# A hybrid decoder step: the Conformer's convolution on VectorE alone, and the triangular inverse by products with the unmasked matrix

**Trace summary.** One profiled execution on the slowest core, in us unless ns is written; L12 is line 12 of the kernel. 1 busy time (PEld: TensorE's weight loads), 2 busy tenths in 40 slices (PEclk: granted clock), 3 DMA queues, 4 the chain that ended last, 5 costly groups with the idle time before them and its releaser, 6 DMA issues.

```text
span 1679.5 us, 17385 instructions
## 1 busy us (share of the span) xinstructions
PE 1433.5 (85%) x6783; PEld 789.6 (47%) x6783; DVE 649.4 (39%) x1420; ACT 277.3 (17%) x589; POOL 175.2 (10%) x140
## 2 busy tenths in 40 slices
PE   5999995884989985999998988886699888888886
PEld 3888875753877564333333333332233332232332
DVE  2461669969933915234333121121112121121214
ACT  1321420131123011111111111110011111111111
POOL 1000028427103500000000000000000000000000
PEclk8999997897896996899999999997699999999999
DMA  9443221153142095799999999998899999999994
GB/s 397 186 148 142 112 100 51 49 201 153 51 172 79 0 377 205 319 419 427 428 427 427 427 427 427 428 428 356 333 428 428 427 428 426 427 428 425 428 428 178
DMA packets 39998, 510.02 MB, mean 304 GB/s; under 512 B 5640, under 2 KB 6152, under 8 KB 9968
## 3 DMA queue, kind: packets, MB, share of 16 engines
q1 hardware_dynamic: 37232, 499.20, 71.5%
q0 software_dynamic: 2384, 8.65, 1.3%
q10 hardware_dynamic: 304, 1.08, 0.2%
HBM read 500.47 MB, written 8.45 MB: 303 GB/s over the span
## 4 chain that ended last, share of the span: by engine, by line
PE 46%; DMA 33%; DVE 15%; issue 4%; ACT 1%; SPq 0%; POOL 0%; POOLq 0%; DVEq 0%; ACTq 0%
DMA ring<-experts_dram 19%; PE ps L424 14%; PE ps L718 13%; PE ps L726 8%; DVE cvT L1207 7%; DMA work<-experts_dram 6%; DMA spare<-experts_dram 4%; PE ps L704 2%; DMA ring<-mix_dram 1%; PE ps L611 1%; DMA Xg<-h2rows_dram,slot_row 1%; PE ps L732 1%; DVE kT L1319 1%; PE ps L713 1%; PE ps L688 1%
## 5 line engine op out<-in xcount | busy, mean ns | idle before, releaser
L718 PE MATMUL ps<-ring,XT 128*64 128x512 f32 x1056 | 250.4, 619 | 39.1 <-DMA ring<-experts_dram 36.9
L424 PE MATMUL ps<-hT,ring 128*128 128x264 f32 x1024 | 238.7, 393 | 0.0
L1516 DVE TENSOR_TENSOR hT<-ps,btab 128x256 f32<-128x256 f32 x64 | 27.2, 425 | 494.5 <-PE ps L732 494.3
L424 PEld LDWEIGHTS ps<-hT,ring 128*128 128x128 f32 x1024 | 198.4, 195 | 34.1 <-issue 0.5
L718 PEld LDWEIGHTS ps<-ring,XT 128*64 128x64 f32 x1056 | 74.9, 141 | 199.9 <-issue 143.7
L718 PE MATMUL ps<-spare,XT 128*64 128x512 f32 x544 | 124.1, 597 | 21.1 <-DMA spare<-experts_dram 21.1
L1207 DVE SCALAR_TENSOR_TENSOR cvT<-uP,pv,cvT 128x256 f32<-128x256 f32 x180 | 139.5, 846 | 0.0
L718 PE MATMUL ps<-work,XT 128*64 128x512 f32 x512 | 118.6, 605 | 17.9 <-DMA work<-experts_dram 17.9
L1451 DVE TENSOR_TENSOR yacc<-yacc,ps 128x264 f32<-128x264 f32 x128 | 55.0, 430 | 177.5 <-PE ps L704 176.4
L726 PE MATMUL ps<-ring,AT 128*64 128x512 f32 x512 | 116.9, 599 | 0.2
L1659 POOL DMA_INDIRECT Xg<-h2rows_dram,slot_row x16 | 16.0, 998 | 697.6 <-DVE yacc L1451 504.0
(11 more groups left out here) (358 smaller groups left out, 1598.2 us busy)
## 6 DMA issues: line engine op xcount, KB each, us to landing
ring<-experts_dram SPq DMA_DIRECT2D x98, 2048.0 KB, 34.7
spare<-experts_dram SPq DMA_DIRECT2D x50, 2048.0 KB, 34.6
work<-experts_dram SPq DMA_DIRECT2D x50, 2048.0 KB, 35.3
ring<-mix_dram SPq DMA_DIRECT2D x32, 2048.0 KB, 7.8
work<-sdn_dram SPq DMA_DIRECT2D x1, 4096.0 KB, 13.2
s_sample_dram<-work SPq DMA_DIRECT2D x1, 4096.0 KB, 12.1
hT<-xT_dram SPq DMA_DIRECT2D x1, 1056.0 KB, 9.9
qT<-xT_dram SPq DMA_DIRECT2D x1, 1056.0 KB, 14.3
```

The costliest lines, as they stand in the source:

```text
L424: mm = pe.matmul(ps[:, n % 2, 0:cols], ring[:, j % RING, k, (n % CPB) * P:(n % CPB + 1) * P], rhs[:, k, 0:cols], start=(k == 0), stop=(k = ...
L718: mm = pe.matmul(ps[CAP * h:CAP * (h + 1), j, :], x, w[:, h * UW + (k % 4) * 512:h * UW + (k % 4 + 1) * 512], start=(k == 0), stop=(k == K ...
L1516: dve.tensor_tensor(glu, both[:, :, 0, :], bias(0), ALU.add).then_inc(chain, 1)
```

**Timings so far.**

| what | value |
|---|---|
| median of 3 runs | 1677.58 us (1673.55 to 1678.08) |
| the profiled execution, its time / its span | 1681.34 us / 1679.5 us |
| busy over the span: TensorE, VectorE, ScalarE, GpSimd | 85%, 39%, 17%, 10% |
| inverse, first chunk, levels 0 to 6 | 247.8 to 340.8 us |
| between the inverses | 340.8 to 371.3 us |
| inverse, second chunk, levels 0 to 6 | 371.3 to 460.0 us |
| chain that ended last, whole span | TensorE 46%, DMA 33%, VectorE 15% |

**Reference program.**

```python
def causal_dwconv(x_ext, w):                      # Conformer: width 31, 1024 channels
    return lax.conv_general_dilated(x_ext, w[:, None, :].astype(x_ext.dtype), window_strides=(1,),
                                    padding='VALID', dimension_numbers=('NWC', 'WIO', 'NWC'),
                                    feature_group_count=x_ext.shape[-1])

def gated_delta_chunked(q, k, v, g, beta, s0):
    ...
    kk = jnp.einsum('nbhid,nbhjd->nbhij', kc * bc[..., None], kc) * decay
    a_mat = jnp.where(idx[:, None] > idx[None, :], kk, 0.0) + jnp.eye(CHUNK, dtype=jnp.float32)
    rhs = jnp.concatenate([vc * bc[..., None], kc * (bc * jnp.exp(gc))[..., None]], axis=-1)
    sol = lax.linalg.triangular_solve(a_mat, rhs, left_side=True, lower=True, unit_diagonal=True)
    ...

    u_val, u_gate = jnp.split(glu, 2, axis=-1)
    u = u_val * jax.nn.sigmoid(u_gate)
    u_ext = jnp.concatenate([buf_glu.astype(u.dtype), u], axis=1)
    cv = causal_dwconv(u_ext, w_dw_conv) + b_dw_conv
```

**Patch.** GpSimd no longer does taps; VectorE does all eight channel blocks, in two rounds of four blocks, 18 taps per level. GpSimd masks the matrix for level 0 alone. From level 1 on, z is the product with the unmasked matrix (bA), copied by ScalarE with its sign turned; the products m then hold wanted and unwanted blocks, and VectorE puts the wanted ones in place with a predicated copy, with the level's mask (lower blocks) for the inverse and the turned mask (upper blocks) for its transpose. The turned masks are a new input, loaded into two tiles early on.

```diff
--- before.py
+++ after.py
@@ -136,7 +136,9 @@
         dcv = sb("dcv", [P, KD, NDE])
         kq = sb("kq", [P, H, NDE, 2])
         bc8 = sb("bc8", [NDE, 2, H, NDE])
-        drow = sb("drow", [H * NDE, 2, P])
+        masks56 = sb("masks56", [P, 2, P])
+        drow = masks56[0:H * NDE, :, :]
+        masks14 = dcol[:, 1:9, :, :].rearrange("p (l a) h b -> p l (a h b)", l=4)
         wba = sb("wba", [P, KD, 2 * H])
         ba = sb("ba", [P, 3, 2 * H])
         gl = sb("gl", [P, 2, H])
...
@@ -306,7 +308,7 @@
                 + [("chunk", n) for n in range(C_GDN, C_GDN + CPB)])
 
         wd = par("w_dw").rearrange("p (k j) -> p k j", j=CC)
-        CONV_DVE, CONV_POOL = ((0, 1, 2), (3, 4, 5)), slice(6, 8)
+        CONV_DVE = ((0, 1, 2, 3), (4, 5, 6, 7))
 
 
         SIDE = {}
...
@@ -352,6 +354,8 @@
                     sp.dma_start(wba[:, :, :], A["wba"]).then_inc(in_mix, 16)
                     sp.dma_start(xD[:, :, :, :], A["qkv_state"]).then_inc(in_mix, 16)
                     sp.dma_start(uD[:, :, :, :], A["glu_state"]).then_inc(in_mix, 16)
+                    sp.dma_start(masks14, A["turned_levels"][:, 0:4, :]).then_inc(in_mix, 16)
+                    sp.dma_start(masks56[:, :, :], A["turned_levels"][:, 4:6, :]).then_inc(in_mix, 16)
             sp.wait_ge(s_ready, NC)
             sp.dma_start(O["s_prompt"], S[:, :, :]).then_inc(out_st, 16)
             sp.wait_ge(conv_done, NQKV)
...
@@ -527,13 +531,13 @@
                 for l in range(LEVELS):
                     s = c * LEVELS + l
                     for g in range(2):
-                        pe.wait_ge(b_ready, s + 1)
                         if l > 0:
                             pe.wait_ge(mt_upd, 2 * s + g - 1)
                         else:
+                            pe.wait_ge(b_ready, c + 1)
                             pe.wait_ge(R_used, c + 1)
                         for h in range(4 * g, 4 * g + 4):
-                            mm = pe.matmul(half(2 + g)[:, h % 4, :], bB[s % 2][:, h, :],
+                            mm = pe.matmul(half(2 + g)[:, h % 4, :], (bB0 if l == 0 else bA)[:, h, :],
                                            ident if l == 0 else bMT[:, h, :], start=True, stop=True)
                         mm.then_inc(z_done, 1)
                     if l == 0:
...
@@ -963,7 +967,7 @@
                             act.wait_ge(qe_ready, c)
                         if l > 1:
                             act.wait_ge(m_done, 2 * (c * (LEVELS - 1) + l - 2) + g + 1)
-                        act.activation(bZ[:, 4 * g:4 * g + 4, :], half(2 + g), ACT.Copy).then_inc(z_copied, 1)
+                        act.activation(bZ[:, 4 * g:4 * g + 4, :], half(2 + g), ACT.Copy, scale=-1.0).then_inc(z_copied, 1)
                     fill(1)
                 fill(1)
                 if c > 0:
...
@@ -1191,6 +1195,7 @@
                 t = (qT, kT)[i // KD][:, i % KD, :]
                 dve.scalar_tensor_tensor(out=t, in0=t, scalar=float(P) ** -0.5 if i < KD else 1.0, in1=rt[:, i % 4, :],
                                          op0=ALU.mult, op1=ALU.mult).then_inc(l2_done, 1)
+            masks = con("levels").bitcast(I32).rearrange("p (l n) -> p l n", l=LEVELS)
             taps = [(k, j) for g in CONV_DVE for j in range(CC) for k in g]
             last = {}
 
...
@@ -1250,21 +1255,24 @@
                     dve.tensor_tensor(qT[:, :, tok], qT[:, :, tok], bZ[:, :, :], ALU.mult).then_inc(qe_ready, 1)
                 for l in range(LEVELS):
                     s = c * LEVELS + l
-                    conf_conv(13)
+                    conf_conv(18)
+                    lower_half = masks[:, l:l + 1, :].to_broadcast([P, 4, P])
+                    upper_half = (masks14[:, l - 1:l, :] if l < 5 else masks56[:, l - 5:l - 4, :]
+                                  ).bitcast(I32).to_broadcast([P, 4, P]) if l > 0 else None
                     for g in range(2):
                         hs = slice(4 * g, 4 * g + 4)
                         idb = ident.unsqueeze(1).to_broadcast([P, 4, P])
                         if l == 0:
                             dve.wait_ge(z_done, 2 * s + g + 1)
                             dve.tensor_tensor(bMT[:, hs, :], idb, half(2 + g), ALU.subtract).then_inc(mt_upd, 1)
-                            dve.tensor_tensor(bM[:, hs, :], idb, bB[s % 2][:, hs, :], ALU.subtract).then_inc(m_upd, 1)
+                            dve.tensor_tensor(bM[:, hs, :], idb, bB0[:, hs, :], ALU.subtract).then_inc(m_upd, 1)
                         else:
                             dve.wait_ge(m_done, 2 * (c * (LEVELS - 1) + l - 1) + g + 1)
                             dve.wait_ge(mt_upd, 2 * s + g - 1)
-                            dve.tensor_tensor(bMT[:, hs, :], bMT[:, hs, :], half(4 + g), ALU.subtract).then_inc(mt_upd, 1)
+                            dve.copy_predicated(bMT[:, hs, :], upper_half, half(4 + g)).then_inc(mt_upd, 1)
                             if l < LEVELS - 1:
                                 dve.wait_ge(m_upd, 2 * (s - c) + g - 1)
-                                dve.tensor_tensor(bM[:, hs, :], bM[:, hs, :], half(6 + g), ALU.subtract).then_inc(m_upd, 1)
+                                dve.copy_predicated(bM[:, hs, :], lower_half, half(6 + g)).then_inc(m_upd, 1)
                 dve.wait_ge(small_exp, c + 1)
                 lk(dve.tensor_tensor(tk[:, 9, c, :], tk[:, 7, c, :], tk[:, 0, c, :], ALU.mult))
                 dve.wait_ge(vk_done, c + 1)
...
@@ -1589,44 +1597,16 @@
             pool.wait_ge(in_x, 16)
             pool.tensor_tensor(qT[:, :, :], hT[:, :, :], hT[:, :, :], ALU.mult).then_inc(m_sq, 1)
             pool.wait_ge(in_cv, 16)
-            chain = [pool_chain, 0]
-            taps = list(range(CC))
-            tap = row[:, :, :].rearrange("p a n -> p (a n)")[:, 0:2 * NPR].rearrange("p (k n) -> p k n", k=2)
-
-            def conf_conv(n):
-
-                for _ in range(min(n, len(taps))):
-                    j = taps.pop(0)
-                    out, src = cvT[:, CONV_POOL, 0:NPR], uP[:, CONV_POOL, j:j + NPR]
-                    if j == 0:
-                        pool.wait_ge(u_ready, KD)
-                    link(pool, chain, pool.tensor_tensor(tap, src, wd[:, CONV_POOL, j:j + 1].to_broadcast([P, 2, NPR]),
-                                                         ALU.mult))
-                    if j == 0:
-                        link(pool, chain, pool.tensor_tensor(
-                            out, tap, par("b_dw")[:, CONV_POOL].unsqueeze(2).to_broadcast([P, 2, NPR]), ALU.add))
-                    elif j < CC - 1:
-                        link(pool, chain, pool.tensor_tensor(out, out, tap, ALU.add))
-                    else:
-                        pool.tensor_tensor(out, out, tap, ALU.add).then_inc(conf_done, 2)
             masks = con("levels").rearrange("p (l n) -> p l n", l=LEVELS)
             for c in range(NC):
                 pool.wait_ge(decay_exp, 2 * c + 2)
                 pool.tensor_tensor(bI[:, :, :], bI[:, :, :], upper.unsqueeze(1).to_broadcast([P, H, P]),
                                    ALU.mult).then_inc(decay_ready, 1)
                 pool.wait_ge(a_ready, c + 1)
-                for l in range(LEVELS):
-                    s = c * LEVELS + l
-                    if l >= 2:
-                        pool.wait_ge(z_done, 2 * (s - 1))
-                        pool.wait_ge(m_upd, 2 * (c * (LEVELS - 1)) + 2)
-                    if l < 2 and c > 0:
-                        pool.wait_ge(u_done, c)
-                    pool.tensor_tensor(bB[s % 2][:, :, :], bA[:, :, :], masks[:, l:l + 1, :].to_broadcast([P, H, P]),
-                                       ALU.mult).then_inc(b_ready, 1)
-                    if l >= 1:
-                        conf_conv(3)
-            conf_conv(len(taps))
+                if c > 0:
+                    pool.wait_ge(u_done, c)
+                pool.tensor_tensor(bB0[:, :, :], bA[:, :, :], masks[:, 0:1, :].to_broadcast([P, H, P]),
+                                   ALU.mult).then_inc(b_ready, 1)
 
             eg = dcol[:, 1, :, :]
             ihb = ident[0:H * NDE, 0:H * NDE].rearrange("p (h b) -> p h b", b=NDE)
...
@@ -1739,6 +1719,7 @@
         "wr": np.ascontiguousarray(f["w_router"][0].reshape(KD, P, E).transpose(1, 0, 2)),
         "btab": np.ascontiguousarray(f["b_gate_up"][0].reshape(E, 2 * KD, P).transpose(2, 0, 1)).reshape(P, -1),
         "bdn": f["b_down"][0], "experts": experts, "mix": mix,
+        "turned_levels": np.ascontiguousarray(consts()[0][:, CV["levels"][0]:CV["levels"][1]].reshape(P, LEVELS, P).transpose(2, 1, 0)[:, 1:]),
         "wba": np.ascontiguousarray(w_in[:, 4 * D:GLU0].reshape(KD, P, 2 * H).transpose(1, 0, 2)),
         "qkv_state": np.pad(qs, ((0, 0), (0, 0), (0, 0), (0, 1))),
         "glu_state": np.pad(us, ((0, 0), (0, 0), (0, 0), (0, 1))),
```

(8 more changed lines are left out.)

**After the run.** New time over old: 0.9698, so faster.

The kernel after takes 1626.57 us (median of 4 runs, 1623.51 to 1631.18) against 1677.83 us (1673.55 to 1681.25): a ratio of 0.9698, with a 95% interval of 0.9666 to 0.973, and 51 us by the medians. The forecast was 1636 us, with 1625 to 1656.

What follows compares the result with a forecast made beforehand. VectorE was taken to bound the two triangular inverses, slowed by GpSimd beside it. Savings of 24 + 20 = 44 us in two chunks, with 2 us left for mismatched hand-overs, gave 1636 us, range 1625 to 1656.

Steps and rivals of the forecast that it cites:

- VectorE set the pace, and GpSimd beside it made it slow: In the two triangular inverses: VectorE busy all 15.00 us of a middle level; eleven taps 8.72 us beside GpSimd, 4.03 without.
- the 0.37 of the forecast: In the levels: each VectorE tap at the quiet price, 4.03 / 11 = 0.37 us.
- what it allowed for gaps: In each level: some gaps added to 18 taps of 0.37 us, about 7.1 us together.
- 62 more instructions on VectorE are worth it: In the levels: VectorE does 18 taps instead of 13, about 7.1 us per level at the quiet price.
- A predicated copy costs what the subtraction cost: VectorE's four updates per level: a predicated copy takes 0.6 to 0.68 us like the subtraction replaced, 2.4 us in all.
- The price that could have made the kernel slower: VectorE's updates: a predicated copy at three times the subtraction, about 1.9 us; any slower outcome had chance 0.04.
- The 1690 us given for that case: Whole kernel at triple copy price: 14.7 us per level on VectorE, some 17 with TensorE waiting, about 1690 us.
- Ten microseconds per level: Levels 0 to 5 of each chunk: 10 us with hand-overs, the last level 9, so 69 us per chunk.
- the 88.7 us taken for the second chunk before: The inverse stage's time in the second chunk of the kernel before, 371.3 to 460.0 us.
- the 2 us set aside for mismatched hand-overs: Inverse stage: 2 us of the 44 us gain left for mismatched hand-overs.
- That the gain comes through to the end: After the inverses: the stage lies on the path to the end, so nearly all of 44 us should come through.

**Why the prediction was right, and where its sum was short.**

**The main cause.** GpSimd no longer runs beside VectorE's taps, the multiply-adds of the convolution. With 62 GpSimd instructions of the old shape put back into the new kernel, doing nothing of use, it took 1675.7 us, 49 more than the 1626.6 without them; with GpSimd as busy there, 67 us, but only writing zeros, it took 1629.0 us. The tap reads two tensors from SBUF, and GpSimd's products and masks read SBUF as well: in the kernel before seven taps took 10 us beside seven GpSimd instructions, and six took 2.45 us with GpSimd idle. The Trainium skill, SBUF — State Buffer, section "Who interferes with whom", says that a VectorE instruction with two SBUF inputs contends with a GpSimd instruction that reads SBUF, and not with one that only writes it. Both runs agree: 1675.7 and 1629.0 us.

**How the 51 us add up.** The 49 us are not a share of the 51, since the kernel before also had GpSimd's masks beside the taps and 62 instructions less on VectorE. In two steps: the new inverse with the old convolution took 1654.8 us, so taking the masks away (and the old form of the inverse with them) gained 23 us; moving GpSimd's taps to VectorE then gained 28. These 28 are what GpSimd's taps had cost VectorE, an estimated 53 us, less the 25 us of the added instructions (62 x 0.40). The 53 are near the 49 measured.

**VectorE set the pace, and GpSimd beside it made it slow: right.** It was read from one row with GpSimd busy (eleven taps in 8.72 us) and one with GpSimd idle (4.03 us). Some of the eleven passed before GpSimd began, so the row showed the price only in part. After the change all 240 taps run at the quiet price, between 458 and 479 ns each, and TensorE's waits for VectorE in the levels shrink from 52 us to 9. A tap follows the next at 0.40 us, not at the 0.37 of the forecast; what it allowed for gaps, to 7.1 us for eighteen, made that good.

**62 more instructions on VectorE are worth it: right.** They cost 25 us of VectorE's time, but the 180 taps it already had fell from 139.5 us to 0.40 x 180 = 72.

**A predicated copy costs what the subtraction cost: right.** 0.61 us from one to the next, against 0.60. The price that could have made the kernel slower, three times the subtraction, did not appear. The 1690 us given for that case does not follow from its own terms: five levels of 17 us in each chunk, instead of 10, are 70 us more than forecast, some 1706; 1690 goes with the 14.7 us of VectorE's work alone.

**Ten microseconds per level: this term was too large.** It allowed 0.5 us for hand-overs between VectorE and TensorE. A middle level took 9.57 us, which is VectorE's own work without a gap, and TensorE's 9.4 us fitted beneath it. Level 0 took 9.2 us in the first chunk: four of its eighteen are first taps, which add the bias and have one tensor input, at 0.33 us each. The two chunks took 65.4 and 64.9 us, not 69 each. Of this 1.1 us is no gain, since the 88.7 us taken for the second chunk before held that much waiting behind its last level. So the levels gave 50.5 us, where the sum had 44.

**The sum stopped at the levels: a term was missing.** GpSimd also held VectorE's short operations ahead of the first level: a small product took 2.32 us in the kernel before and 0.16 after, a copy 1.07 and 0.18, a pair of products 1.22 and 0.34, while GpSimd worked on its masks and first taps. The first level starts 3.05 us earlier for it. Another 0.8 us came between the chunks, and the 2 us set aside for mismatched hand-overs were not needed. So the sum of 42 us met 54.4 in the profiled executions and 51 by the medians. The misses that count went the same way, and the measured 1626.6 us lies inside the range by only 1.6.

**The two halves.** With the convolution moved and the old inverse kept, the kernel took 1642.0 us; with the new inverse and the old convolution, 1654.8. Each half takes one share of GpSimd's work from beside the taps, its taps or its masks. The gains, 36 and 23 us, add up to more than 51, because the masks cost less beside eighteen taps: in that run's trace several were held themselves (8.59 us for 2.35) and cost their level nothing. Whether the new inverse gains anything else was not tried by itself, but the traces leave little: with the old inverse kept, the decode step starts 12.7 us later than in the kernel after, and 10.8 of these are VectorE's instructions held beside masks (a small product of 2.32 us for 0.16, two first taps of 2.77 for 0.72, rows of taps of 9.54 and 11.40 for 7.20).

**That the gain comes through to the end: right.** The decode step starts 54.35 us earlier, and from there to the end the kernel takes 1196.5 us, against 1199.9 before, so nothing was given back later.

**What to carry to other kernels.**

Before giving GpSimd a share of elementwise work, read VectorE's mean and longest time of an instruction in stretches with GpSimd busy and with it idle. Where VectorE's instructions read two tensors from SBUF and GpSimd's read SBUF, GpSimd's "free" work is paid for by VectorE: here 62 instructions of GpSimd, of 1.1 to 1.25 us and worth 25 us on VectorE, cost 49, which is about the length of each less one tap. If GpSimd must have work beside such a stretch, the runs here show two kinds that left VectorE's main work alone: fills, and work beside VectorE instructions that take one of their two inputs from PSUM.

**What the runs showed of the hardware that was not expected.**

- The holding goes both ways. With GpSimd under way, VectorE passes about one tap per GpSimd instruction (eighteen taps in 19.54 us). A GpSimd instruction that begins amid a row of taps is sometimes held to the end of the whole row (8.59 us for a mask of 2.35, 5.84 for a product of 1.1), not just of the tap in front of it, and sometimes gets in at once and holds the taps (2.47 us for a mask that began 0.84 us into a row; 2.35 for the one at 281.12 us in the kernel before, after six taps). What decides it is not settled.
- VectorE's updates were not held: in the kernel before, subtractions that read one tensor from SBUF and one from PSUM took 0.68 us each from 276.40 to 278.88 us while a GpSimd sum ran from 277.46 to 278.74. The Trainium skill, SBUF — State Buffer, section "Who interferes with whom", has it that a VectorE instruction with at most one SBUF input, outside its two-port modes, does not contend with GpSimd; the trace agrees.
- A multiply-add by two scalars, with one tensor input, was held by fills that leave the two-input taps alone (a mean of 600 against 397 ns). The same section of the Trainium skill says that such an instruction can enter a two-port mode, and contends with GpSimd then; the number fits, but no run here shows the mode.
- In the levels after, VectorE's 9.57 us and TensorE's 9.4 us, at the full granted clock, are nearly equal. Which of them a further change would have to relieve was not tried.
